# Pool projections and the first gate moved into the recurrence's block; sample outer product moved to VectorE; sample state stored later

## The chip, the core and the metric

The kernel runs on one core of one Trainium2 chip. A core has TensorE (matmuls, PE in the profile; its weight loads are PEld), VectorE (DVE), ScalarE (ACT), GpSimd (POOL) and SyncE (SP), which here issues every transfer between HBM and SBUF. The engines run side by side and wait for each other through semaphores. TensorE's clock is granted at one of two levels, 1.2 or 2.4 GHz; the profile gives it as 0.5 and 1.0. The metric is the device time of one execution in microseconds (us).

## What is computed

One decoder layer for 512 prompt rows and 8 sample rows: an adaptive layer norm, a combined projection `h @ w_in`, an RWKV-7 recurrence over its r, k, v columns, a pooling branch over four channel groups, a gated sum of both, an output projection, and a convolutional feed-forward part. What the change touches:

```python
proj = h @ w_in                      # columns: r | k | v | loras | pool (512) | gate_pool (1024) | gate_rwkv (1024)
# recurrence, per head and step
S = S * w_t - sa * (kk_t * a_t) + v_t * k_t          # sa = S @ kk_t ;  y = S @ r_t
# pool branch, groups g with windows 2, 4, 8, 16
diff   = (windowed mean of p_in) - p_in
mixed  = einsum(diff, pool_w) * pool_scale
y_pool = mixed @ w_branch_pool
merged = sigmoid(gate_pool) * y_pool + sigmoid(gate_rwkv) * y_rwkv
mod    = c @ ada_w + ada_b           # six modulation vectors; four of them are made beside the gates
```

## The kernel before

Activations lie transposed, channels on partitions. A weight block is 128 columns of a weight matrix (128x8x128 fp32, 512 KB; 256 KB for the pool branch). Each goes the same way: SyncE loads it into a slot of RAW (`w_load`, L218), ScalarE rounds it into Wh (`split`, L838 in the recurrence, L1625 behind it), VectorE subtracts for the rest Wl (`lo`, L976 and L1873), and TensorE runs three products per step (`kstep`, L231), 8 steps to a block. There are three slots in turn. Blocks are numbered: 26 to 29 are the pool projections, 30 to 45 the sixteen gates, 46 to 53 the pool branch's output blocks, 54 to 61 the rwkv branch's, 62 to 69 the output projection. In this text gate p is block 30+p; L numbers are lines of the kernel before.

Every engine works through its own list in the order in which the code is written. The list is cut into program blocks, and at the end of each all engines meet.

**The recurrence's block** has eight slots (c = 0 to 7), one for each pair of heads. A slot is a chain of small 64x64 matmuls, evictions and VectorE steps. In slots 0 to 6 `dense(n)` puts steps of the next slot's three projections between the links of that chain, 24 steps in all; slot 7 has none. After slot 7 TensorE still centres the last output (L630) and sums its squares (L634), then ScalarE and VectorE finish the group norm.

**The next program block** holds what this text is about. TensorE: transposes of the sample rows (L1379), four pool projections, with the 128x128 pool matmul `mix(g)` (L1372) of each group behind the next, then gates 0 to 15, each followed from p = 1 on by `ada_batch(p)`, then the pool branch's eight blocks (e = 0 to 7, 4 steps each), then the rwkv branch's eight (8 steps each). `ada_batch(p)` is two things: `ada_turn` (L1404), four small transposes of modulation rows that ScalarE has copied out, and `ada_rows` (L1397), 16 matmuls on each of two modulation weight blocks (AD, 512 KB, three buffers). The turns wait for ScalarE's copies (L1661) of the batch before.

ScalarE, for each gate p: the sigmoid out of PSUM, then `split_n` of block 33+p, which waits for that block's transfer, then `mixed` (where there is one), then the batch's `ada_mod` (L1655) and `ada_copy` (L1661).

SyncE, for p = 1 to 15: load block 33+p, then the modulation blocks 2p+1 and 2p+2. Modulation block n waits until `ada_rows(n - 3)` has freed its buffer; what stands behind it in SyncE's list waits with it. The first sample state transfers and small rows stand ahead of this loop.

VectorE: `pooled(g)` (window sums, L1892 to L1906), `mix_lo(g)` (L1910), a `lo` for each block, and between them the update of the sample state S0 (128x2048 operations at L1940 to L1955, two halves). GpSimd makes the outer product of v and k for it (TB, L2307).

The rwkv branch needs the prompt's x reloaded (XA, 2 MB) later; its load is issued once block 53 is done on TensorE, ahead of block 56's in SyncE's list. YG, the recurrence's result, is rounded by ScalarE (`ygh`, L1699) and VectorE (`ygl`, L2015); TensorE's block 54 waits for `ygl` k at its step k.

The lines that order SyncE and the modulation work before:

```python
for p in range(1, NG):                       # NG = 16, SyncE
    load(B_GATE + 3 + p)
    for n in (2 * p + 1, 2 * p + 2):
        if n < NA: load_ada(n)               # n >= 3 waits ada_used n + 2
...
def ada_batch(p):                            # TensorE
    if p >= 2: ada_turn(2 * (p - 2)), ada_turn(2 * (p - 2) + 1)
    if p <= NA // 2: ada_rows(2 * (p - 1)), ada_rows(2 * (p - 1) + 1)
```

Of the kernel before, what the change touches and what calls it, by code (L numbers as in the profile page):

```python
# [20 lines left out]
F32 = mybir.dt.float32  # L21
# [81 lines left out]
def slot_of(n):  # L103

    if n < B_POOL:
# [11 lines left out]
def build(nc, i, o):  # L117
    es = ExitStack()
    with es:
# [321 lines left out]
        with ExitStack() as sc:  # L441
# [39 lines left out]
            WK = sb("WK", [P, C], ctx=sc)  # L481
            I2 = CST[:, C_I2:C_I2 + C]
# [63 lines left out]
            def _(sp):  # L546
# [7 lines left out]
                def block_in(c, q):  # L554
                    w_load(sp, num(c, q), num(c, q) % 3, cols("in", W_COL[q] + c))
# [8 lines left out]
                for c in range(KT):  # L564
# [5 lines left out]
                    if c < KT - 1:  # L570
                        block_in(c + 1, K_)
                wkv_out(KT - 2)
                wkv_out(KT - 1)
                sp.wait_ge(S("wk_out"), 16 * KT)

            @block.tensor
            def _(pe):
# [5 lines left out]
                def project(n, pj, k0, k1):  # L583
                    c, q = divmod(n - B_RKV, 3)
                    if k0 == 0:
                        pe.wait_ge(S("w_lo"), n + 1)
                        if n >= B_RKV and q == K_:
                            pe.wait_ge(S("xs"), n)
                        elif n >= B_RKV and q == R_:
                            pe.wait_ge(S("alpha"), c + 1)  # L590
                            after(pe, "lnv", c - 1)
                        elif n >= B_RKV:
                            pe.wait_ge(S("ssm"), c + 1)
                    for k in range(k0, k1):
                        mm = kstep(pe, PJ[pj], n % 3, k, Hh, Hl, k, k == 0, k == KT - 1, nb)
# [31 lines left out]
                def center(c, nxt):  # L627
                    pe.wait_ge(S("yf"), c + 1)
                    pe.wait_ge(S("alpha"), c + 3) if nxt else pe.wait_ge(S("gte"), KT)
                    pe.matmul(PJ[1][:, 0, :], ctr, YF[:], start=True, stop=True).then_inc(S("mm_gn"), 1)  # L630

                def variance(c):
                    pe.wait_ge(S("yq"), c + 1)
                    pe.matmul(PJ[1][:, 1, :], bones, YQ, start=True, stop=True).then_inc(S("mm_gn"), 1)  # L634

                def slot(c):
# [3 lines left out]
                    def dense(n):  # L640
                        if not nxt:
                            return
# [146 lines left out]
                    for j in range(1, NJ):  # L789
# [10 lines left out]
                        if j == 3 and nxt:  # L800
                            gate(c + 1)
                        else:
                            dense(1)
# [18 lines left out]
                center(KT - 1, False)  # L822
                variance(KT - 1)

            @block.scalar
            def _(act):
# [6 lines left out]

                def split(n):
                    slot = n % 3
                    act.wait_ge(S(f"w_load{slot}"), 16 * (n // 3 + 1))
                    after(act, "prj", n - 2)
# [44 lines left out]
                def center(c):  # L882
                    act.wait_ge(S("mm_gn"), 2 * c + 1)
                    act.activation(YQ, PJ[1][:, 0, :], ACT.Square).then_inc(S("yq"), 1)
                    act.activation(YF[:], PJ[1][:, 0, :], ACT.Copy)

                def slot(c):
# [10 lines left out]
                    if nxt:  # L898
                        decays(c + 1)
                        split(num(c + 1, R_))  # L900
                        split(num(c + 1, V_))
                    for lv in range(1, LEVELS - 1):
# [8 lines left out]
                        if lv == 2:  # L911
# [3 lines left out]
                            if nxt:  # L915
                                shift(num(c + 1, K_), 0, mu(c + 1, K_))
                        if lv == 3 and nxt:
                            square(c + 1)
                        if lv == 3 and c + 2 < KT:
# [7 lines left out]
                    if nxt:  # L927
                        shift(num(c + 1, R_), 1, mu(c + 1, R_))
                    act.wait_ge(S("mm_w"), c + 1)
                    act.activation(W[:, 1::2, :, :].rearrange("p j s t -> p j (s t)"), B[1].rearrange("p (j t) -> p j t", j=4), ACT.Copy).then_inc(S("w_ev"), 1)  # L930
                    if nxt:
                        bonus(c + 1)
                        gates(c + 1)
                    act.wait_ge(S("mm_y"), c + 1)
# [34 lines left out]
                center(KT - 1)  # L969
                roots(KT + 2, slice(TN, TN + T), ("lnv", KT))  # L970

            @block.vector
            def _(dve):
                def lo(n):
                    dve.wait_ge(S("w_hi"), n + 1)
                    dve.tensor_tensor(Wl[:, n % 3], RAW[:, n % 3], Wh[:, n % 3].bitcast(F32), ALU.subtract).then_inc(S("w_lo"), 1)  # L976
# [71 lines left out]
                def slot(c):  # L1048
# [1310 lines left out]
```

## Time and profile before

| | us |
|---|---|
| median of 3 runs (1270.5 to 1271.72) | 1270.6 |
| the profiled execution's own time | 1269.56 |
| its span, first to last instruction | 1267.8 |
| TensorE busy in the span | 1137.2 (90%) |
| VectorE busy | 705.6 (56%) |
| ScalarE busy | 486.8 (38%) |
| GpSimd busy | 107.3 (8%) |

Durations and positions in this text are of that one profiled execution; positions are us from the span's start. A busy TensorE is not TensorE at its peak, and an idle engine costs nothing unless another waits for it. In a row of the trace, "[2.98 <-DVE GR L2019]" says that the engine stood idle for 2.98 us before the instruction, and which instruction ended that.

### The profile page before, as it was taken

What the parts mean: (1) busy time and instruction counts of PE and PEld (TensorE: products, weight loads), DVE (VectorE), ACT (ScalarE), POOL (GpSimd) and SP (SyncE); (2) the same over time, 40 slices, a digit from 0 to 9 for tenths busy, and PEclk for the clock granted to TensorE, in tenths of its full rate; (3) what the DMA queues carried; (4) which work ended last, traced back from release to release, by engine and by line L of the source; (5) the groups of instructions that cost most, each with busy time, mean ns of one, the idle gap of its engine ahead of it and who ended that gap; (6) DMA issues with size and microseconds to landing.
All of it is one profiled execution on the core that took longest, in us unless ns stands there. A gap on an engine that the chain in (4) does not pass through costs nothing.

```text
span 1267.8 us, 34796 instructions
## 1 busy us (share of the span) xinstructions
PE 1137.2 (90%) x15404; PEld 1034.9 (82%) x15404; DVE 705.6 (56%) x1126; ACT 486.8 (38%) x800; POOL 107.3 (8%) x153
## 2 busy tenths in 40 slices
PE   3967999999999997589999999789998999779995
PEld 1356888888888885489999999689998999779995
DVE  2134665666666755378712554866757665633226
ACT  0335533534445333333343323555343534422221
POOL 0000220211302202020000000500000000000000
PEclk9969999999999999699999999899999999989998
DMA  8330220220220100456895733133222222342321
GB/s 258 139 101 8 54 58 5 57 58 3 58 57 4 41 3 5 149 135 179 221 261 162 214 104 97 50 96 89 83 83 83 83 87 79 102 136 80 90 68 68
DMA packets 185119, 117.49 MB, mean 93 GB/s; under 512 B 6324, under 2 KB 177130, under 8 KB 184705
## 3 DMA queue, kind: packets, MB, share of 16 engines
q1 hardware_dynamic: 184993, 115.57, 31.1%
q8 instruction: 108, 1.77, 0.6%
q14 instruction: 18, 0.15, 0.0%
HBM read 108.40 MB, written 7.34 MB: 91 GB/s over the span
## 4 chain that ended last, share of the span: by engine, by line
PE 31%; DVE 9%; issue 8%; ACT 6%; DMA 2%; DVEq 1%; ACTq 0%; POOL 0%; SPq 0%; POOLq 0%
PE PJ L231 24%; PE PJ L223 4%; ACT Wh L1625 2%; ACT ACC L1823 2%; DVE ACC L2219 2%; DVE ACC L2220 1%; DVE ACC L2227 1%; PE BB L1397 1%; DVE ACC L2225 1%; DMA RAW<-in_w_in_dram 1%; ACT ACC L1821 1%; DVE Wl L1873 1%; DMA RAW<-in_w_branch_rwkv_dram 1%; ACT SFh L1830 1%; DVE DF L1906 1%
## 5 line engine op out<-in xcount | busy, mean ns | idle before, releaser
L231 PE MATMUL PJ<-Hh,Wh 128*128 128x260 f32 (+2 forms) x1184 | 263.6, 304 | 34.5 <-DVE Wl L1873 16.9
L231 PE MATMUL PJ<-Hh,Wl 128*128 128x260 f32 (+2 forms) x1184 | 242.5, 287 | 1.4 <-issue 1.4
L231 PE MATMUL PJ<-Hl,Wh 128*128 128x260 f32 (+2 forms) x1184 | 242.9, 287 | 0.0
L231 PEld LDWEIGHTS PJ<-Hh,Wh 128*128 128x128 f32 x1184 | 186.6, 192 | 55.8 <-issue 28.1
L1873 DVE TENSOR_TENSOR Wl<-RAW,Wh 128x1024 fp32r<-128x1024 f32 (+2 forms) x108 | 125.6, 1165 | 161.9 <-ACT Wh L1625 157.1
L231 PEld LDWEIGHTS PJ<-Hh,Wl 128*128 128x128 f32 x1184 | 187.1, 192 | 1.6 <-issue 1.6
L231 PEld LDWEIGHTS PJ<-Hl,Wh 128*128 128x128 f32 x1184 | 186.6, 192 | 0.0
L1625 ACT ACTIVATE Wh<-RAW 128x1024 fp32r<-128x1024 f32 (+2 forms) x112 | 113.2, 1014 | 148.6 <-PE PJ L231 99.9
L2219 DVE SCALAR_TENSOR_TENSOR ACC<-ACC,CP 128x512 f32<-128x512 f32 x88 | 66.1, 751 | 71.5 <-ACT ACC L1823 69.9
L1172 POOL TENSOR_TENSOR MO<-BP,CST 128x512 f32<-128x512 f32 x40 | 55.7, 1400 | 307.2 <-DVE KP L1055 250.4
L231 PE MATMUL PJ<-SFh,Wh 128*128 128x256 f32 (+1 forms) x308 | 64.4, 291 | 13.5 <-DVE Wl L1873 13.5
L231 PE MATMUL BB<-Hh,Wh 128*128 128x260 f32 x320 | 65.2, 285 | 0.3 <-DVE Wl L1873 0.3
L231 PE MATMUL BB<-Hl,Wh 128*128 128x260 f32 x320 | 64.5, 283 | 0.0
L231 PE MATMUL BB<-Hh,Wl 128*128 128x260 f32 x320 | 64.3, 283 | 0.0
L231 PE MATMUL PJ<-SFl,Wh 128*128 128x256 f32 (+1 forms) x308 | 62.9, 285 | 0.0
L231 PE MATMUL PJ<-SFh,Wl 128*128 128x256 f32 (+1 forms) x308 | 62.3, 284 | 0.0
L231 PEld LDWEIGHTS PJ<-SFh,Wh 128*128 128x128 f32 x308 | 48.3, 191 | 14.0 <-issue 13.6
L1830 ACT ACTIVATE SFh<-ACC 128x520 f32 (+1 forms) x22 | 14.0, 639 | 108.6 <-DVE ACC L2227 108.6
L231 PEld LDWEIGHTS BB<-Hh,Wh 128*128 128x128 f32 x320 | 49.2, 188 | 1.5 <-issue 1.2
L231 PEld LDWEIGHTS BB<-Hl,Wh 128*128 128x128 f32 x320 | 49.4, 189 | 0.0
L231 PEld LDWEIGHTS BB<-Hh,Wl 128*128 128x128 f32 x320 | 49.4, 188 | 0.0
L231 PEld LDWEIGHTS PJ<-SFl,Wh 128*128 128x128 f32 x308 | 48.5, 191 | 0.0
(365 smaller groups left out, 2146.8 us busy)
## 6 DMA issues: line engine op xcount, KB each, us to landing
RAW<-in_w_in_dram SPq DMA_DIRECT2D x46, 512.0 KB, 5.2
RAW<-in_ffn_up_dram SPq DMA_DIRECT2D x44, 512.0 KB, 3.8
AD<-in_ada_w_dram SPq DMA_DIRECT2D x21, 512.0 KB, 5.6
RAW<-in_ffn_down_dram SPq DMA_DIRECT2D x16, 512.0 KB, 4.0
RAW<-in_ada_w_dram SPq DMA_DIRECT2D x11, 512.0 KB, 5.7
RAW<-in_ada_w_dram SPq DMA_DIRECT2D x2, 2048.0 KB, 10.7
ACC<-in_ada_w_dram SPq DMA_DIRECT2D x2, 2048.0 KB, 13.6
RAW<-in_w_branch_rwkv_dram SPq DMA_DIRECT2D x8, 512.0 KB, 4.9
```

The source lines that it names most:

```text
L223: mm = pe.matmul(out, w[:, slot, kw, :], x[:, kx, c0:c0 + n], start=first and w is Wh and x is xh, stop=last and w is Wl)
L231: mm = pe.matmul(out[:, b, 0:nb[b]], w[:, slot, kw, :], x[:, kx, c0:c0 + nb[b]], start=first and w is Wh and x is xh, stop=last and w is Wl)
L1172: pool.tensor_tensor(MO[:, lv % 2], BP[:, :, 0, :], rows8(CST[:, C_OFF + C * lv:C_OFF + C * (lv + 1)]), ALU.mult).then_inc(S("mo"), 1)
L1397: mm = pe.matmul(B[2 + n % 2][32 * g:32 * g + 32, 0:P], CT[:, k, :], AD[n % 3][:, k, :], start=k < 4, stop=k >= 4, tile_position=(0, 32 * g))
L1625: act.activation(Wh[:, slot, 0:kn], RAW[:, slot, 0:kn], ACT.Copy).then_inc(S("w_hi"), 1)
L1821: act.activation(pu, ps, ACT.Copy)
L1823: ev = act.activation(pc, ps, ACT.Identity, bias=CP[:, 3, hf, r:r + 1], scale=CP[:, 2, hf, r:r + 1])
L1830: act.activation(dyn(SFh, 2 * m + r), CV[r][0], ACT.Copy).then_inc(S("sfh"), 1)
L1873: dve.tensor_tensor(Wl[:, slot, 0:kn], RAW[:, slot, 0:kn], Wh[:, slot, 0:kn].bitcast(F32), ALU.subtract).then_inc(S("w_lo"), 1)
L1906: dve.scalar_tensor_tensor(DF[:, T:TN], PS8[:], 1.0 / w, PN[:, g, PB + T:PB + TN], ALU.mult, ALU.subtract).then_inc(S("df"), 1)
L2219: dve.scalar_tensor_tensor(cv[:, 0:T], u[:, k:k + T], w, cv[:, 0:T], ALU.mult, ALU.add)
L2220: dve.scalar_tensor_tensor(cv[:, T:TN], st[:, :, k], w, cv[:, T:TN], ALU.mult, ALU.add).then_inc(S("cv"), 1)
```

## The change

Four things are moved.

1. Slot 7 of the recurrence now runs `dense` too, on pool blocks 26, 27 and 28 in place of a next slot's projections; pool block 29 and gate block 30 are projected around and behind the centring. Their splits, `lo`s, evictions to PN (four tiles laid over tiles that are free by then) and loads move with them, and blocks 32 and 33 are loaded there.
2. In the next program block TensorE begins with gate 1. `mix(0)` stands behind gate 1, `mix(1)` and `mix(2)` behind gate 2, `mix(3)` behind gate 3. The modulation batches move two gates later, `ada_batch(3)` being the first; the last two stand behind pool branch blocks e = 2 and 3. DF has two buffers, the mixes use two pairs of banks.
3. The outer product v k is made by VectorE in `renew`, one 128x2048 operation in each half; GpSimd's is gone.
4. The 2 MB store of the sample state stands behind SyncE's gate loop, ahead of pool branch block 50's load; before it stood at p = 10. On VectorE and ScalarE the rounding of YG stands at e = 4 to 7 in place of 3 to 6 and 2 to 5.

Cut to its core:

```diff
     def block_in(c, q):
-        w_load(sp, num(c, q), num(c, q) % 3, cols("in", W_COL[q] + c))
+        w_load(sp, num(c, q), num(c, q) % 3, cols("in", W_COL[q] + c if c < KT else 26 + q))
...
     def dense(n):
-        if not nxt:
-            return
         for st in range(done[0], done[0] + n):
...
     center(KT - 1, False)
+    project(B_POOL + 3, 1, 0, 2)
     variance(KT - 1)
+    project(B_POOL + 3, 1, 2, KT)
+    project(B_GATE, 0, 0, KT)
...
     for p in range(1, NG):
-        load(B_GATE + 3 + p)
+        load(B_GATE + 4 + p)
+        if p == 1:
+            sp.wait_ge(S("po"), 1)
+            sp.dma_start(o["pool_p"][0, 0], PO[0:PB, :]).then_inc(S("po_out"), 16)
+            sp.dma_start(o["pool_s"][0, :, PB - 1, :], PO[PB:PB + NS, :]).then_inc(S("po_out"), 16)
         for n in (2 * p + 1, 2 * p + 2):
             if n < NA:
                 load_ada(n)
...
-        if p == 10:
-            sp.wait_ge(S("s_new"), 1)
-            sp.dma_start(o["wkv_s"][0]...).then_inc(S("out"), 16)
-    for n in range(B_GATE + 3 + NG, B_OUT):
+    sp.dma_start(o["wkv_s"][0]...).then_inc(S("out"), 16)
+    for n in range(B_GATE + 4 + NG, B_OUT):
         load(n)
...
     def ada_batch(p):
-        if p >= 2:
+        if p >= 4:
             for n in range(2):
-                ada_turn(2 * (p - 2) + n)
-        if p <= NA // 2:
+                ada_turn(2 * (p - 4) + n)
+        if p <= NA // 2 + 2:
             for n in range(2):
-                ada_rows(2 * (p - 1) + n)
+                ada_rows(2 * (p - 3) + n)
...
-    if h == 0:
-        dve.wait_ge(S("vk"), 1)
-    step(dve.tensor_tensor(vals(S0, h), vals(S0, h), vals(TB, h), ALU.add))
+    step(dve.tensor_tensor(TA[:], VEC[:, VV, HV * h:HV * h + HV].unsqueeze(2)..., row(VK), ALU.mult))
+    stepped_all()
+    step(dve.tensor_tensor(vals(S0, h), vals(S0, h), TA[:], ALU.add))
...
-        if 3 <= e < 7:
-            for c in range(2 * (e - 3), 2 * (e - 3) + 2):
+        if 4 <= e:
+            for c in range(2 * (e - 4), 2 * (e - 4) + 2):
                 dve.wait_ge(S("ygh"), c + 1)
                 dve.tensor_tensor(YGl[:, c, :], YG[:, c, :], YGh[:, c, :].bitcast(F32), ALU.subtract)
```

**SyncE's list at the first modulation loads.** RAW<-in_w_in is a weight block (L218), the AD tiles and RAW<-in_ada_w are modulation blocks. Before, from modulation block 0 on; the weight rows are blocks 34, 35 and 36:

```order
L1286 DMA RAW<-in_ada_w_dram 128x8x128
L1286 DMA AD1_8101<-in_ada_w_dram 128x8x128
L1286 DMA AD2_8102<-in_ada_w_dram 128x8x128
L218 DMA RAW<-in_w_in_dram 128x8x128 [waits w_lo]
L1286 DMA RAW<-in_ada_w_dram 128x8x128 [waits ada_used]
L1286 DMA AD1_8101<-in_ada_w_dram 128x8x128 [waits ada_used]
L218 DMA RAW<-in_w_in_dram 128x8x128 [waits w_lo]
L1286 DMA AD2_8102<-in_ada_w_dram 128x8x128 [waits ada_used]
L1286 DMA RAW<-in_ada_w_dram 128x8x128 [waits ada_used]
L218 DMA RAW<-in_w_in_dram 128x8x128 [waits w_lo]
```

And now; the weight rows are blocks 35, 36 and 37:

```order
L1319 DMA RAW<-in_ada_w_dram 128x8x128
L1319 DMA AD1_8410<-in_ada_w_dram 128x8x128
L1319 DMA AD2_8411<-in_ada_w_dram 128x8x128
L218 DMA RAW<-in_w_in_dram 128x8x128 [waits w_lo]
L1336 DMA out_pool_p_dram<-PO_8401 15x512 [waits po]
L1337 DMA out_pool_s_dram<-PO_8401 8x512
L1319 DMA RAW<-in_ada_w_dram 128x8x128 [waits ada_used]
L1319 DMA AD1_8410<-in_ada_w_dram 128x8x128 [waits ada_used]
L218 DMA RAW<-in_w_in_dram 128x8x128 [waits w_lo]
L1319 DMA AD2_8411<-in_ada_w_dram 128x8x128 [waits ada_used]
L1319 DMA RAW<-in_ada_w_dram 128x8x128 [waits ada_used]
L218 DMA RAW<-in_w_in_dram 128x8x128 [waits w_lo]
```

The same pair of modulation loads (3 and 4, which wait for `ada_rows(0)` and `(1)`) stood ahead of block 35 and now stands ahead of block 36, while those rows have moved from behind gate 1 to behind gate 3.

**VectorE's list behind the pool branch's last window sum.** Wl is a `lo`, MXl a `mix_lo`, TA and S0 the sample state's work. Before, from `mix_lo(2)` on:

```order
L1910 TENSOR_TENSOR MXl_8104<-MF_8091,MXh_8103 128x520 [waits mxh]
L1873 TENSOR_TENSOR Wl<-RAW,Wh 128x1024 [waits w_hi]
L1910 TENSOR_TENSOR MXl_8104<-MF_8091,MXh_8103 128x520 [waits mxh]
L1873 TENSOR_TENSOR Wl<-RAW,Wh 128x1024 [waits w_hi,ld_vec,ld_s]
L1940 TENSOR_TENSOR TA_8095<-S0_8092,VEC_8096 128x2048
L1942 TENSOR_REDUCE SMP<-TA_8095 128x32 [waits rs_]
L1873 TENSOR_TENSOR Wl<-RAW,Wh 128x1024 [waits w_hi,rs_]
```

And now:

```order
L1928 TENSOR_TENSOR MXl_8413<-MF_8399,MXh_8412 128x520 [waits mxh]
L1889 TENSOR_TENSOR Wl<-RAW,Wh 128x1024 [waits w_hi]
L1928 TENSOR_TENSOR MXl_8413<-MF_8399,MXh_8412 128x520 [waits mxh]
L1961 TENSOR_TENSOR TA_8404<-S0_8402,VEC_8405 128x2048 [waits ld_vec,ld_s]
L1963 TENSOR_REDUCE SMP<-TA_8404 128x32 [waits rs_]
L1967 TENSOR_TENSOR S0_8402<-S0_8402,VEC_8405 128x2048 [waits rs_]
L1968 TENSOR_TENSOR TA_8404<-SMP,VEC_8405 128x2048
L1889 TENSOR_TENSOR Wl<-RAW,Wh 128x1024 [waits w_hi,rs_]
```

The `lo` that stood between `mix_lo(3)` and the state's first operation is gone, and the next one (block 35's, which gate 5 needs) has four operations of the state ahead of it.

## Rows read from the trace of the kernel before

**Rows 1.** Busy time by stage: stretch and length, each engine, clock, DMA

```profile
core 0: us, PE busy (x) PEld busy (x) DVE busy (x) ACT busy (x) POOL busy (x), PEclk, DMA share, GB/s
425.20:475.00 49.80, 49.08 (x1164) 41.87 (x1166) 32.60 (x49) 21.58 (x37) 9.59 (x12) 1.00 0.05 12
475.00:512.20 37.20, 26.34 (x996) 21.19 (x992) 19.98 (x34) 12.34 (x20) 8.12 (x11) 0.95 0.02 5
512.20:529.20 17.00, 6.04 (x14) 2.14 (x12) 4.29 (x8) 6.74 (x9) 0.00 (x0) 0.50 0.34 88
529.20:569.70 40.50, 36.60 (x262) 35.57 (x263) 27.87 (x39) 15.71 (x24) 7.06 (x1) 0.92 0.63 186
569.70:705.50 135.80, 135.40 (x1498) 131.26 (x1498) 71.36 (x65) 48.35 (x117) 0.00 (x0) 1.00 0.70 195
```

**Rows 2.** Timeline, centring to gate 1: start, duration, engine, line, operation, [idle before <-releaser]

```profile
512.22 2.07 PE L630 MATMUL PJ<-YF,CTR 128*128 128x512 f32 x2
...
523.02 1.88 PE L1379 MATMUL BB<-CST,SMP 128*48 128x128 f32 x8 [5.97 <-PEq L441]
529.20 0.81 PE L231 MATMUL PJ<-Hh,Wh 128*128 128x264 f32 x2 [4.30 <-DVE Wl L1873]
...
539.38 7.03 DVE L1906 SCALAR_TENSOR_TENSOR DF<-PS,PN 128x8 f32<-128x8 f32 x1
...
568.20 1.04 PE L1372 MATMUL BB<-DF,PW 128*128 128x260 f32 x4
569.08 0.60 PE L1433 MATMUL BB<-CST,PN 128*23 128x128 f32 x4
```

**Rows 3.** Groups by line of the stretch 425 to 475: busy, mean ns | idle before

```profile
L580 PE MATMUL PJ<-SM,CST 128*128 128x260 f32 x8 | 2.3, 407 | 0.0
```

**Rows 4.** Timeline: rows of batch 1, turns of batch 2, ScalarE's split of block 35

```profile
575.79 0.62 PE L1397 MATMUL BB<-AD,CT 128*32 128x128 f32 x16
582.17 0.51 PE L1404 MATMUL BB<-CST,UO 128*128 128x9 f32 x4
...
584.11 1.06 ACT L1625 ACTIVATE Wh<-RAW 128x1024 fp32r<-128x1024 f32 x1 [1.13 <-DMA RAW<-in_w_in_dram]
```

**Rows 5.** Timeline around the store of the sample state: SyncE, ScalarE, TensorE

```profile
642.86 1.15 SPq L1314 DMA_DIRECT2D out_wkv_s_dram<-S  x1
...
654.24 1.06 ACT L1625 ACTIVATE Wh<-RAW 128x1024 fp32r<-128x1024 f32 x1 [5.45 <-DMA RAW<-in_w_in_dram]
...
655.84 0.61 PE L1404 MATMUL BB<-CST,UO 128*128 128x9 f32 x4 [0.37 <-ACT UO L1661]
656.38 1.32 PE L1397 MATMUL BB<-AD,CT 128*32 128x128 f32 x32
```

**Rows 6.** Timeline of VectorE and ScalarE: last window sum, a `mixed`, a state operation

```profile
562.40 0.71 DVE L1892 TENSOR_TENSOR WS<-PN 128x526 f32<-128x526 f32 x1 [1.39 <-ACT PN L1647]
...
566.68 0.17 DVE L1906 SCALAR_TENSOR_TENSOR DF<-PS,PN 128x8 f32<-128x8 f32 x1
...
569.85 0.84 ACT L1634 ACTIVATE MF<-BB,PV 128x260 f32<-128x260 f32 x2
570.72 0.64 ACT L1637 ACTIVATE MXh<-MF 128x520 fp32r<-128x520 f32 x1
...
573.14 2.28 DVE L1940 TENSOR_TENSOR TA<-S,VEC 128x2048 f32<-128x2048 f32 x1
```

**Rows 7.** Timeline: the load of XA, the split of block 56, the stall behind it

```profile
705.52 0.37 SPq L1322 DMA_DIRECT2D XA<-in_x_prompt_dram  x1
...
716.90 1.06 ACT L1625 ACTIVATE Wh<-RAW 128x1024 fp32r<-128x1024 f32 x1 [13.12 <-DMA RAW<-in_w_branch_rwkv_dram]
...
719.97 0.53 PE L231 MATMUL PJ<-Hh,Wh 128*128 128x260 f32 x2 [2.98 <-DVE GR L2019]
```

**Rows 8.** Busy time and clock of one of the us behind that stall

```profile
721.00:722.00 1.00, 1.00 (x6) 1.00 (x6) 1.00 (x2) 1.00 (x2) 0.00 (x0) 0.50 0.89 303
```

**Rows 9.** The page's DMA issues: count, KB each, median us from issue to landing

```profile
RAW<-in_w_in_dram SPq DMA_DIRECT2D x46, 512.0 KB, 5.2
```

More of the change, by code:

```diff
@@ L481, in build @@
             WK = sb("WK", [P, C], ctx=sc)
+            PN = [place(n, [P, PB + TN], over) for n, over in (("PN0", "SW"), ("PN1", "WL"), ("PN3", "A2"))]
+            PN.insert(2, place("PN2", [P, PB + TN], "A2", PB + TN + 1))
             I2 = CST[:, C_I2:C_I2 + C]
@@ L569, in _ @@
                         wkv_out(c - 2)
-                    if c < KT - 1:
-                        block_in(c + 1, K_)
+                    block_in(c + 1, K_)
+                block_in(KT, R_)
+                block_in(KT, V_)
                 wkv_out(KT - 2)
+                for n in range(B_POOL + 3, B_POOL + 6):
+                    w_load(sp, n, slot_of(n), cols("in", 26 + n - B_POOL), ring=2 if n < B_POOL + 5 else 5)
+                w_load(sp, B_GATE + 2, slot_of(B_GATE + 2), cols("in", 32))
                 wkv_out(KT - 1)
+                w_load(sp, B_GATE + 3, slot_of(B_GATE + 3), cols("in", 33))
                 sp.wait_ge(S("wk_out"), 16 * KT)
@@ L933, in slot @@
                         gates(c + 1)
+                    else:
+                        split(B_POOL + 3)
                     act.wait_ge(S("mm_y"), c + 1)
@@ L969, in _ @@
                 center(KT - 1)
+                split(B_GATE)
+                pooled(2)
                 roots(KT + 2, slice(TN, TN + T), ("lnv", KT))
+                pooled(3)
+                split(B_GATE + 1)
             @block.vector
@@ L1298, in _ @@
                 sp.dma_start(RKB[:, 2, :], i["gn_b"][0].rearrange("(h d) -> h d", h=H).unsqueeze(0).to_broadcast([NS, H, HD])).then_inc(S("ld_rk"), 16)
-                for n in range(B_GATE, B_GATE + 4):
-                    load(n)
                 for n in range(3):
@@ L1369, in mix @@
                 pe.wait_ge(S("df"), g + 1)
-                after(pe, "mf", g)
+                after(pe, "mf", g if g != 2 else 0)
                 for b in range(2):
-                    mm = pe.matmul(B[2 + b][:, 0:260], PW[:, g, :], DF[:, 260 * b:260 * b + 260], start=True, stop=True)
+                    mm = pe.matmul(B[MIX_B[g] + b][:, 0:260], PW[:, g, :], DF[g % 2][:, 260 * b:260 * b + 260], start=True, stop=True)
                 mm.then_inc(S("mm_mix"), 1)
@@ L1380, in _ @@
                 mm.then_inc(S("t_vt"), 1)
-                for q in range(NPOOL):
-                    n = B_POOL + q
-                    pe.wait_ge(S("w_lo"), n + 1)
-                    after(pe, "pn", q - 1)
-                    for k in range(KT):
-                        mm = kstep(pe, PJ[q % 2], slot_of(n), k, Hh, Hl, k, k == 0, k == KT - 1)
-                    mm.then_inc(S("prj"), 1)
-                    if q > 0:
-                        mix(pe, q - 1)
                 def ada_rows(n):
@@ L1637, in mixed @@
                     act.activation(MXh[:, g, :], MF[:], ACT.Copy).then_inc(S("mxh"), 1)
-                for n in range(B_POOL, B_POOL + 3):
-                    split_n(n)
                 act.wait_ge(S("t_vt"), 1)
@@ L1644, in _ @@
                 v.then_inc(S("vt"), 1)
[L1645 to L1650 removed]
+                split_n(B_GATE + 2)
                 def ada_mod(n):
```

214 lines of the change are left out of this document (114 added, 100 removed).

## The prediction

> **What bounds the kernel now.** I read the busy time by stage first. TensorE is the bound nearly everywhere: in slot 6 of the recurrence it is busy 49.1 of 49.8 us, and from gate 1 to the end of the pool branch 135.4 of 135.8 [rows 1]. Between these lie three stages in which it isn't: slot 7 (26.3 of 37.2), the centring and the change of program block (6.0 of 17.0, all of it at the lower clock, 0.50) and the pool projections (36.6 of 40.5) [rows 1]. The timeline of TensorE names the waits: 5.97 us for the end of the program block, 4.30 us for the first weight block behind it, and the first pool difference, whose last 8-column VectorE operation takes 7.03 us while GpSimd makes the outer product [rows 2]. So there is time to be had between 475 and 570. Then I read the stage behind it, which has none to give, for what keeps it full: each transfer must be there before ScalarE comes to it.
>
> **Part 1, the projections in the recurrence's block: ahead by 29 us.** A block is 8 steps, 5.76 us from the rows of batch 1 to the turns behind gate 2 (582.17 - 576.41) [rows 4]; I use 5.8, 0.73 a step. Slot 7 gets 24 steps, as slot 6 has them. Slot 6 also has three pair products of the next slot (1.1 each, [rows 3] has two of the three) and two lora products (about 1.3 in all); without them slot 7 is 49.8 - 3.4 - 1.3 = 45.1 us. It is now PE-bound, so its old idle time is gone. It can't well be under 37.2 + 17.4 - 10.9 (all its idle time) = 43.7, nor over 49.8. Centring then starts at 475.0 + 45.1 = 520.1; I call this C. Behind it, at full clock: 1.1 centre (half of the 2.07 at the lower clock, [rows 2]), 1.5, 1.1, 4.4 and 5.8 for two steps, squares, six steps and gate 0. The group norm's chain on ScalarE and VectorE hides under them. Then 0.5 for the change of block and 0.95 for the transposes (1.88 at the lower clock [rows 2]); no transfer is waited for, since blocks 29 to 33 were loaded in the block before. Gate 1 starts at C + 15.4 = 535.5 in place of 569.7, but with 4 x 1.04 + 0.60 = 4.8 us of mixes and transposes [rows 2] still to do. Ahead: 34.2 - 4.8 = 29.4 us.
>
> **Part 2, gates 1 to 3: 3.4 us back.** Gate 1, mix 0, transposes, gate 2, mixes 1 and 2, gate 3 end at C + 36.8. But block 35's load stands behind the 2 MB state, block 34, the small rows and three modulation blocks, 4.75 MB from C + 16.5 on. At 310 GB/s (from the 2 MB store to the landing of the block behind it, with 1 MB in front: 3.5 MB in 11.4 us [rows 5]) it lands near C + 32. ScalarE waits for it ahead of `mixed(1)`; then come 1.5 [rows 6] for that, 0.7 `mix_lo(1)`, and window sum 3 behind it on VectorE, 4.45 (562.40 to 566.85) [rows 6]. So mix 3 starts at C + 40.2 rather than C + 36.8. With it and the rows of batch 3 (1.1) this stage ends at C + 42.4 = 562.5.
>
> **Part 3, the modulation batches: the cost.** SyncE's list and TensorE's have been shifted by different amounts. Before, the pair of modulation loads in front of block 33+p's load waited for the rows of batch p-1. Now the pair in front of block 33+p's load waits for the rows of batch p. ScalarE takes batch p's copies only behind the split of block 33+p, and TensorE's batch p+1 begins with turns that wait for these copies. That is a ring: rows of p, two modulation loads and the block's load, split, copies, turns and rows of p+1. Its length can be read. From the end of the rows to the landing of the block behind two modulation blocks: 584.11 - 576.41 = 7.7 us [rows 4]. From a landing that comes late to the end of the next rows: 654.24 to 657.70 = 3.46 us, the one place before where ScalarE's copies held TensorE, released there by the store's delay [rows 5]. Sum 11.2 us a batch, where TensorE's own work is 5.8 + 1.5 = 7.3. TensorE idles 3.8 us of each; before, the slack of a whole batch hid all of it.
>
> Counted from the rows of batch 3 at 562.5:
> - to 4: 11.2, and `mixed(3)` in front of the copies (1.5, less 0.4 without `ada_mod`): 12.3.
> - to 5: gate 5 needs block 35's `lo`, which on VectorE stands behind `mix_lo(3)` and four state operations: 7.7 + 1.0 + 1.5 + 0.7 + 4 x 2.28 [rows 6] + 1.2 = 21.2 from batch 3, so 8.9 behind batch 4; then 5.8 and 1.5: 16.2.
> - to 13: 8 x 11.2 = 89.6. The outer product's two operations (2 x 2.28 on VectorE) lie under these waits and cost nothing; without them, up to 0.7 at gate 6.
> - to 17: 4 x 10.4 = 41.6, since the blocks loaded here are 256 KB and split faster. Of these the last two hold pool branch blocks of only 2.9 us.
> - to 18: block 50's load stands behind one modulation block and the 2 MB store, 9.6 us by the same 310 GB/s, plus 3.1: 12.7. Before, the store cost TensorE 0.37 [rows 5]; the pool branch's short blocks don't hide it.
> - blocks e = 3 to 7 and the last turns: 15.8.
>
> The pool branch ends at 562.5 + 172.4 + 15.8 = 750.7, against 705.5 [rows 1]: 45 us later, the 29 of part 1 included.
>
> **Part 4, the rwkv branch: 7 us.** XA's load is issued as the pool branch ends (705.52), block 56's behind it is split at 716.90, TensorE gets to block 56 at 719.97 after a stall of 2.98 and then has the lower clock [rows 7, 8]. Now `ygl(6)` and `ygl(7)` stand behind block 56's `lo` on VectorE, and `ygh` behind its split on ScalarE. So block 54 stops at its step 6 until about 14.3 us past the pool branch's end, and block 55 is still to come: 14.3 + 2 steps at the lower clock 2.9 + 5.9 = 23.1, where it was 14.5, plus the 1.8 that the lower clock cost behind that stall. Cost: 7 us.
>
> **The clock: 5 us.** After idle times of about 4 us TensorE ran at 0.50 for some 3.4 us [rows 2, 8]. The ring has an idle time of 3.8 in each of 14 batches. If the clock falls there, turns and rows (1.5 us) take half as long again, 0.75 each; the gate that follows is hidden in the ring. I take half of them: 5, between 0 and 10.5.
>
> The Trainium skill ("TensorE: Matmul & The Clock Gate", HAM oscillation) tells of a kernel in which each tile's wait for a transfer made every next tile start at the lower clock. By that rule the upper end, 10.5, would hold, and 5 us more than forecast. No run here shows it yet.
>
> **Sum.** 1269.6 of the profiled execution + 45 + 7 + 5 = 1326.6, in terms of the median (1.0 higher) about **1327 us**.
>
> **Rivals.**
> - Faster: the ring closes faster than TensorE's own 7.3 us. Then the idle times stay away, part 1 survives, and what is left is 3.4 + 7 + some 6 of VectorE and the store: 1270.6 - 29.4 + 16.4 = **1258**. Decides: the landing would have to come 3.9 us after the rows (7.3 - 3.46). For: nothing in the rows; against: one 512 KB block alone takes 5.2 [rows 9], and two stand in front of it. 5%, and 1% for another fast way. That half of this gain is eaten and the time comes out level: 2%.
> - The ring is shorter: the queue is empty when its loads come, and each takes only the median 5.2 us of a block [rows 9]. The last of the three is issued about 1.0 behind the rows, so it lands at 6.2 in place of 7.7: 14 x 1.5 = 21 less, **1306**, and 1301 if the clock costs nothing. For: TensorE waits, and nothing else is in the queue. Against: nothing else was in it at 576 either, and three blocks share its rate. 13%. [...]
> - The change doesn't do what it says in slot 7: the steps stretch the chain instead of filling it, to 49.8 or more: 5 us on top, **1332**; with the clock falling in every batch, 1338. 14%.
> - The forecast, 1313 to 1332: 65%.
>
> **Chances and range.** Faster by over 0.2% 6%, within 0.2% (about what a measurement of this kernel can tell from no change) 2%, slower 92%. The range is 1300 to 1342: from the short ring without loss by the clock to slot 7 and the clock at their upper ends and some 4 us beyond, for stops in gates 4 to 6 that I may have missed.
>
> **What would show it.** Right: slot 7 about 45 us, full; ScalarE's split in the gates ended by a transfer each time, TensorE's turns by ScalarE's copy with 3 to 4 us of idle time, batches 11 us apart; one stop inside block 54. Wrong: batches 7.3 us apart, or stops that end in `lo` (VectorE) rather than in the copy.

## The result, and the profile after the change

The changed kernel takes **1333.2 us** (median of 4 runs, 1328.2 to 1338.8) where the kernel before took 1270.6 beside it (4 runs, 1267.9 to 1271.7): 1.050 times as long, 95% interval 1.045 to 1.054. The prediction was 1327, range 1300 to 1342. The profiled execution took 1333.15; its rows follow. Line numbers are those of the changed kernel; for those that matter here: rows of a batch L1416 (before L1397), turns L1423 (L1404), split L1647 (L1625), copies L1675 (L1661), `lo` L1889 (L1873), mixes L1402 (L1372), `ygl` L2034 (L2015).

From the page, its span, TensorE's busy time, and TensorE and its clock in 40 slices:

```profile
span 1331.4 us, 34799 instructions
...
PE 1161.4 (87%) x15404; PEld 1055.2 (79%) x15404; DVE 701.2 (53%) x1131; ACT 485.7 (36%) x800; POOL 100.0 (8%) x152
...
PE   4958999999999999868786879978999999959996
...
PEclk9978999999999999968888789989999999979998
```

Slices 19 to 24 read 9 in both lines before (90% or more). They now read 6 to 8. The busy time by stage answers [rows 1]: slot 6, slot 7, centring to gate 1, gates 1 to 3, batches 4 to 18, the rest of the pool branch, the rwkv branch and what follows.

```profile
core 0: us, PE busy (x) PEld busy (x) DVE busy (x) ACT busy (x) POOL busy (x), PEclk, DMA share, GB/s
426.40:476.20 49.80, 49.08 (x1164) 41.90 (x1165) 33.75 (x50) 22.54 (x38) 9.61 (x12) 1.00 0.16 45
476.20:524.50 48.30, 45.02 (x1140) 39.23 (x1137) 24.00 (x37) 16.40 (x25) 8.19 (x11) 1.00 0.17 47
524.50:539.40 14.90, 14.57 (x113) 13.36 (x109) 5.95 (x13) 8.14 (x11) 0.00 (x0) 1.00 0.14 38
539.40:569.90 30.50, 24.20 (x199) 22.41 (x197) 16.84 (x36) 13.37 (x21) 0.00 (x0) 0.89 0.58 176
569.90:747.10 177.20, 128.77 (x1189) 120.08 (x1189) 62.69 (x49) 34.90 (x95) 0.00 (x0) 0.81 0.49 140
747.10:764.40 17.30, 17.30 (x138) 17.26 (x135) 9.46 (x14) 7.15 (x13) 0.00 (x0) 0.90 0.21 61
764.40:850.00 85.60, 76.22 (x625) 75.87 (x624) 37.02 (x54) 24.32 (x33) 0.00 (x0) 0.94 0.45 137
```

Gate 1 starts at 539.4 instead of 569.7: part 1 did its work. Then batches 4 to 18 take 177.2 us, of which TensorE idles 48.4, and DMA is busy half of the time, less than the 0.70 before. So neither TensorE nor the transfers' rate is what this stage waits for. The waits of TensorE in that stretch (engine, tile and line that waited, what ended it: total, times, longest):

```profile
PE BB L1423 <- ACT UO L1675: 36.3, 13, 6.4
PE PJ L231 <- DVE Wl L1889: 8.0, 1, 8.0
PE BB L1423 <- ACT MF L1656: 4.2, 1, 4.2
```

The turns wait 13 times for ScalarE's copies. One turn of the ring, in the timeline of TensorE, SyncE and ScalarE (start, duration, engine, line, operation, [idle before <-releaser]):

```profile
610.91 1.10 PE L1416 MATMUL BB<-AD,CT 128*32 128x128 f32 x16
611.20 0.37 SPq L1319 DMA_DIRECT2D RAW<-in_ada_w_dram  x1
...
612.05 1.40 SPq L1319 DMA_DIRECT2D AD<-in_ada_w_dram  x1
...
613.50 0.58 SPq L218 DMA_DIRECT2D RAW<-in_w_in_dram  x1
...
620.48 1.06 ACT L1647 ACTIVATE Wh<-RAW 128x1024 fp32r<-128x1024 f32 x1 [10.17 <-DMA RAW<-in_w_in_dram]
621.45 0.41 ACT L1669 ACTIVATE MOD<-BB,PV 128x9 f32<-128x9 f32 x2
...
621.75 0.44 ACT L1675 ACTIVATE UO<-BB 128x128 f32<-128x128 f32 x2
...
622.08 1.02 PE L1423 MATMUL BB<-CST,UO 128*128 128x9 f32 x4 [3.26 <-ACT UO L1675]
```

The reader can follow the dependence downwards. The rows end at 612.0; the two modulation loads are issued as each half of them ends, block 39's load behind them; it lands at 620.5 and only then ScalarE splits, copies, and lets the turns go. It is the chain of [rows 4] with the slack of one batch gone.

VectorE from `mix_lo(3)` to block 35's `lo`, behind which gate 5 waited its 7.98 us:

```profile
579.81 0.70 DVE L1928 TENSOR_TENSOR MXl<-MF,MXh 128x520 fp32r<-128x520 f32 x1 [11.99 <-ACT MXh L1659]
580.43 2.28 DVE L1961 TENSOR_TENSOR TA<-S,VEC 128x2048 f32<-128x2048 f32 x1
...
589.60 1.23 DVE L1889 TENSOR_TENSOR Wl<-RAW,Wh 128x1024 fp32r<-128x1024 f32 x1
```

And the rwkv branch, where XA's load, block 56's behind it, its split and the stop inside block 54 answer [rows 7]:

```profile
764.37 0.37 SPq L1350 DMA_DIRECT2D XA<-in_x_prompt_dram  x1
...
764.78 8.26 SPq L218 DMA_DIRECT2D RAW<-in_w_branch_rwkv_dram  x3
...
775.03 1.06 ACT L1647 ACTIVATE Wh<-RAW 128x1024 fp32r<-128x1024 f32 x1 [11.35 <-DMA RAW<-in_w_branch_rwkv_dram]
...
778.01 0.80 PE L231 MATMUL PJ<-Hh,Wh 128*128 128x260 f32 x2 [9.38 <-DVE Hl L2034]
```

### The profile page after: what moved, and what is told of

Read it like the earlier page. It is cut to its first block, busy times and chain, and to the rows that moved or that the text cites. A ratio compares the mean times of both kernels' runs of the same rounds, so it can differ in the third digit from the quotient of the medians.

```text
span 1331.4 us, 34799 instructions
## 1 busy us (share of the span) xinstructions
PE 1161.4 (87%) x15404; PEld 1055.2 (79%) x15404; DVE 701.2 (53%) x1131; ACT 485.7 (36%) x800; POOL 100.0 (8%) x152
## 4 chain that ended last, share of the span: by engine, by line
PE 25%; issue 9%; DVE 9%; DMA 7%; ACT 7%; SPq 2%; DVEq 1%; ACTq 0%; POOL 0%; POOLq 0%
PE PJ L231 17%; DMA RAW<-in_w_in_dram 4%; PE PJ L223 4%; DMA RAW<-in_w_branch_pool_dram 2%; ACT Wh L1647 2%; ACT ACC L1839 2%; DVE ACC L2238 2%; PE BB L1416 2%; DVE ACC L2239 1%; DVE ACC L2246 1%; DVE ACC L2244 1%; ACT ACC L1837 1%; SPq L1319 1%; DVE Wl L1889 1%; PE BB L1423 1%
## 5 line engine op out<-in xcount | busy, mean ns | idle before, releaser
L231 PE MATMUL PJ<-Hh,Wh 128*128 128x260 f32 (+1 forms) x1184 | 270.0, 310 | 46.6 <-DVE Wl L1889 21.6
L231 PEld LDWEIGHTS PJ<-Hh,Wh 128*128 128x128 f32 x1184 | 190.1, 195 | 71.0 <-issue 33.6
L231 PE MATMUL PJ<-Hl,Wh 128*128 128x260 f32 (+1 forms) x1184 | 245.3, 289 | 0.0
L231 PE MATMUL PJ<-Hh,Wl 128*128 128x260 f32 (+1 forms) x1184 | 244.4, 288 | 0.5 <-issue 0.5
L1889 DVE TENSOR_TENSOR Wl<-RAW,Wh 128x1024 fp32r<-128x1024 f32 (+2 forms) x102 | 118.3, 1162 | 205.4 <-ACT Wh L1647 200.5
L1647 ACT ACTIVATE Wh<-RAW 128x1024 fp32r<-128x1024 f32 (+2 forms) x106 | 106.9, 1012 | 269.3 <-PE PJ L231 108.9
L231 PEld LDWEIGHTS PJ<-Hl,Wh 128*128 128x128 f32 x1184 | 189.6, 195 | 0.0
```

The source lines that it names most:

```text
L231: mm = pe.matmul(out[:, b, 0:nb[b]], w[:, slot, kw, :], x[:, kx, c0:c0 + nb[b]], start=first and w is Wh and x is xh, stop=last and w is Wl)
L1647: act.activation(Wh[:, slot, 0:kn], RAW[:, slot, 0:kn], ACT.Copy).then_inc(S("w_hi"), 1)
L1889: dve.tensor_tensor(Wl[:, slot, 0:kn], RAW[:, slot, 0:kn], Wh[:, slot, 0:kn].bitcast(F32), ALU.subtract).then_inc(S("w_lo"), 1)
```

## The experiments

The theory is the ring. Its rivals are that the time goes to something the change did beside it (VectorE's outer product, the state work, the later start of the batches), or that the loads are limited by total traffic, so that their order is of no use. Times of "before" beside each kernel were 1268.6 to 1271.8.

**1. ScalarE's copies ahead of the split.** One link of the ring is opened; SyncE's loads stay as the change has them.

```diff
-                    split_n(B_GATE + 3 + p)
+                    if p < 3:
+                        split_n(B_GATE + 3 + p)
...
                         ada_batch(p)
+                        split_n(B_GATE + 3 + p)
...
-                    split_n(B_PB + 3 + e)
                     if e < 4:
                         ada_batch(NG + e)
+                    split_n(B_PB + 3 + e)
```

> The changed kernel, with ScalarE's mods and copies of batch p put ahead of the split of block 33+p (gates 3 to 15 and pool blocks e = 0 to 3). SyncE's list is untouched, so the block still lands some 8 us behind the rows. Ring theory: the turns no longer wait for the landing, batches come 7.3 us apart as before; positions then are batch 5 at 589, batch 15 at 663, pool branch end near 700 in place of 764.4, time 1262 to 1280, about 1269. Rival (transfers or VectorE are the bound, the waits would merely move to another place): batches stay 10 us or more apart, TensorE waits for Wl or for the modulation blocks instead, time above 1310.

Measured: 1268.8 (10 runs, 1261.6 to 1272.9), 0.999 of before (0.996 to 1.002). TensorE's waits between 524 and 790:

```profile
PE PJ L231 <- DVE Hl L2036: 9.8, 1, 9.8
PE BB L1402 <- DVE DF L1926: 6.6, 1, 6.6
PE BB L1423 <- ACT UO L1675: 3.9, 1, 3.9
PE PJ L231 <- DVE Wl L1891: 2.7, 1, 2.7
PE BB L1416 <- DMA RAW<-in_ada_w_dram: 0.5, 1, 0.5
```

64 us came back by the order of two calls in ScalarE's list, and the batches are 7.3 us apart again (turns of batches 6 to 13 from 596.59 to 647.84). Of the 13 waits for copies one is left, the store's. The others are the single stops that the change also made; they are taken up below.

**2. The ring opened at SyncE instead.**

```diff
-                    for n in (2 * p + 1, 2 * p + 2):
-                        if n < NA:
+                    for n in (2 * p - 1, 2 * p):
+                        if n >= 3:
                             load_ada(n)
...
                     load(n)
+                    if n == B_GATE + 4 + NG:
+                        load_ada(NA - 1)
```

> The changed kernel, with SyncE's modulation loads moved one iteration back: iteration p loads modulation blocks 2p-1 and 2p, so that the pair ahead of block 33+p's load waits for the rows of batch p-1, as before the change. ScalarE's and TensorE's lists are untouched. Ring theory: same cure from the other end, time 1262 to 1280, within 4 us of the kernel with the copies first. Rival (order of the loads doesn't matter, total traffic does): above 1310.

Measured: 1270.8 (10 runs, 1267.9 to 1272.6), ratio 1.001 (0.998 to 1.004). Blocks now land just as ScalarE comes to them (its waits at two of them, at 604.14 and 611.90, are 0.66 and 1.10 us where they were some 10). Two edits on two engines, each opening another link, give the same time. The traffic is the same in both, so the rival of total traffic falls.

**3. The ring put into the kernel before.** Only SyncE's loop is changed.

```diff
                 for p in range(1, NG):
-                    load(B_GATE + 3 + p)
                     for n in (2 * p + 1, 2 * p + 2):
                         if n < NA:
                             load_ada(n)
+                    load(B_GATE + 3 + p)
```

> The kernel before, with nothing changed but SyncE's loop: the two modulation loads of iteration p stand ahead of the load of block 33+p, so that they wait for the rows of batch p and the block waits with them. Ring theory: 14 batches grow from 7.3 to 11.2 or 11.5 us, the store adds some 6, time 1315 to 1340, about 1330; ScalarE's splits end with a transfer, TensorE's turns with ScalarE's copy. Rival (the loss in the changed kernel comes from VectorE's outer product, from the moved state work or from the later start of the batches): 1268 to 1280.

Measured: 1322.1 (4 runs, 1316.9 to 1324.9), ratio 1.040 (1.036 to 1.045): 52 us slower than before, without any other part of the change. TensorE's waits between 560 and 760:

```profile
PE BB L1404 <- ACT UO L1661: 27.7, 14, 4.3
PE BB L1404 <- issue: 2.9, 1, 2.9
```

From the turns at 609.3 to those at 699.2 eight batches take 11.2 us each. The other parts of the change aren't needed for the loss; experiments 1 and 2 show that they don't make it either.

**4. The ring made one transfer shorter.**

```diff
-                    load(B_GATE + 4 + p)
...
-                    for n in (2 * p + 1, 2 * p + 2):
-                        if n < NA:
-                            load_ada(n)
+                    load_ada(2 * p + 1)
+                    load(B_GATE + 5 + p)
+                    if 2 * p + 2 < NA:
+                        load_ada(2 * p + 2)
```

> The changed kernel, with the load of block 33+p standing between the two modulation loads that wait for the rows of batch p, in place of behind both. The ring is the same, but one transfer shorter. If the ring's length is the transfers' (rows to landing 6.8 to 8.5 us for three 512 KB loads), two loads land near 5.5 us behind the rows and each of 13 batches is 2.0 to 2.5 us shorter: about 1304 (1298 to 1312). If the wait is a fixed latency that one transfer more or less doesn't change: 1329 or more. If one 512 KB transfer and its predecessor cost in proportion to bytes alone (a third of 7.9 = 2.6 off): 1299.

Measured: 1300.8 (5 runs, 1295.1 to 1302.5), ratio 1.026. SyncE's issues and the split that waits for them; the rows in question run from 603.0 to 604.9:

```profile
604.08 0.37 SPq L1319 DMA_DIRECT2D RAW<-in_ada_w_dram  x1
604.49 1.37 SPq L218 DMA_DIRECT2D RAW<-in_w_in_dram  x1
...
610.50 1.06 ACT L1648 ACTIVATE Wh<-RAW 128x1024 fp32r<-128x1024 f32 x1 [7.45 <-DMA RAW<-in_w_in_dram]
```

From the rows' end to the landing it is 5.6 us here, and 5.7 in the mean of ten batches (4.9 to 6.3), where it was 7.6. These 1.9 us have two parts. From the issue of the block's own load to its landing it is 5.8 in the mean, where it was 6.6, so 0.8 is the landing itself. The other 1.1 is the issue: the load now waits for only half of the rows and stands behind one modulation load, and SyncE issues it as the rows end (604.49 against their end at 604.9), where the changed kernel issued it 1.0 later in the mean (613.50 against 612.0 in the turn shown above). A batch takes 9.1 where it took 11.6 (batches 6 to 13: turns from 602.45 to 666.27, against 609.71 to 690.98); the last 0.5 of this lies in turns and rows, which were slow in fewer batches. So the ring's length follows the loads that stand in it, their wait and issue as much as their bytes.

**5. The outer product on VectorE, alone in the kernel before.**

```diff
-                    if h == 0:
-                        dve.wait_ge(S("vk"), 1)
-                    step(dve.tensor_tensor(vals(S0, h), vals(S0, h), vals(TB, h), ALU.add))
+                    step(dve.tensor_tensor(TA[:], VEC[:, VV, HV * h:HV * h + HV].unsqueeze(2)..., row(VK), ALU.mult))
+                    stepped_all()
+                    step(dve.tensor_tensor(vals(S0, h), vals(S0, h), TA[:], ALU.add))
...
-                pool.tensor_tensor(TB[:], ...).then_inc(S("vk"), 1)
```

> The kernel before, with the sample outer product made by VectorE in two 128x2048 operations (2.28 us each) and GpSimd's one operation gone. If GpSimd's operation is what stretched the 8-column operation to 7.03 us and if VectorE has room in the gates, the time falls by 4 to 6 us: 1264.5 to 1266.5. Rival: the 7 us come from another cause, no change or up to 4.6 us slower (VectorE's added work met by TensorE).

Measured: 1264.9 (12 runs, 1259.3 to 1272.7) against 1269.7 (29 runs), ratio 0.997 (0.9945 to 0.9997), so 4 to 5 us, though the interval nearly reaches no change. The trace says where: the first group's 8-column VectorE operation, which took 7.03 us, and the first mix, which waited 3.89 for it [rows 2]:

```profile
536.26 0.17 DVE L1906 SCALAR_TENSOR_TENSOR DF<-PS,PN 128x8 f32<-128x8 f32 x1
...
539.38 1.04 PE L1372 MATMUL BB<-DF,PW 128*128 128x260 f32 x4
```

The first mix has no wait and the full clock (1.04 us, against 2.07 in the kernel before), and from the transposes to mix 3 it is 5.5 us shorter (519.81 to 559.51, against 523.02 to 568.20). GpSimd's one operation in that stage took 7.06 us [rows 1], and the 8-column operation lasted as long. The Trainium skill ("SBUF — State Buffer", Who interferes with whom) has the second of two such operations blocked until the first has ended; by that rule, the trace agrees. VectorE's two added operations cost TensorE next to nothing: from mix 3 to XA's load it is 137.6 us (559.51 to 697.13), against 137.3 before. This part of the change is a small gain in itself.

**6. YG's rounding ahead of its neighbours, in the changed kernel.**

```diff
                     if e < 4:
+                        split_n(B_PB + 3 + e)
                         ada_batch(NG + e)
                     else:
...
                             act.activation(YGh[:, c, :], ...).then_inc(S("ygh"), 1)
+                        split_n(B_PB + 3 + e)
```

On VectorE `lo` moves behind `ygl` likewise.

> The changed kernel, with only the rounding of YG moved ahead of its neighbours at e = 4 to 7: ygh ahead of the split on ScalarE, ygl ahead of lo on VectorE. Theory: the stop of 9.38 us inside block 54 goes and only the 3 us that block 56 itself costs TensorE (as before the change) come in its place, so 6 to 8 us back: 1325 to 1327. Rival: the stop moves whole to block 56 (the load of XA in front of it is the limit), time 1331 to 1334.

Measured: 1319.7 (4 runs, 1318.0 to 1326.4), 5 us below the theory's range. The trace divides the 13 that it gained: from XA's issue to the end of the span it is 559.5 us (1318.2 - 758.66) where it was 567.0 (1331.4 - 764.37), 7.5 us from the edit, and the stop in block 54 is a stop of 2.81 at block 56. The other 5.7 lie ahead of XA, where the edit has not reached yet: the turns have the lower clock in fewer batches (3 after batch 4, against 6). Nothing in the edit explains these, so the expectation was missed by something that this run doesn't settle; the changed kernel's own four runs spread over 10.6 us.

**7. Block 35's `lo` ahead of the state operations, in the changed kernel** (each later `lo` moves up one place).

```diff
                 mix_lo(3)
+                lo_n(B_GATE + 5)
...
                 read(SA, 0, VKK)
                 decay(0)
-                lo_n(B_GATE + 5)
+                lo_n(B_GATE + 6)
                 renew(0)
```

> The changed kernel, with block 35's lo ahead of the first four state operations on VectorE, and each later lo one place earlier between the state operations. Theory: gate 5's wait of 7.98 us for lo goes, the interval from batch 4 to 5 shrinks from 18.0 to the ring's 11.5, nothing else changes: 1325.5 to 1328. Rival: the state operations now hold up later gates or the ring eats the gain, time 1331 to 1336.

Measured: 1325.4 (4 runs, 1324.0 to 1327.4), ratio 1.045. Turns of batch 4 to turns of batch 5: 10.8 us (580.70 to 591.49), before the edit 19.3 (580.05 to 599.38). The order of VectorE's list was this term's cause, and the outer product had no part in it.

**8. Everything mended**: edits 1, 2, 6 and 7 together, the store back at p = 10, and `mixed(1)` ahead of the split of block 35.

```diff
                     elif p == 2:
                         mixed(1)
+                        split_n(B_GATE + 3 + p)
                         mixed(2)
```

> The changed kernel with every wait that was found mended: SyncE's modulation loads one iteration back and ScalarE's copies ahead of the split (no ring), mixed(1) ahead of split(35), YG's rounding ahead of split and lo, block 35's lo ahead of the state operations, the state's store back at p = 10. From the kernel with the copies first (1268.8), whose trace has four waits on TensorE: 6.64 for the window sum of mix 3 goes, 3.88 behind the store goes, of 9.79 in block 54 some 3 stay, 2.67 for block 35's lo goes: 20 us less, 1249 (1243 to 1256), faster than both kernels. Rival: the waits are laid over one another or the transfers become the bound (1.5 MB in each 7.3 us plus the store), 1258 to 1266.

Measured: **1245.0** (5 runs, 1240.2 to 1246.9), ratio 0.981 (0.978 to 0.984). The stages of gates 1 to 3 and of all that follows up to the rwkv branch:

```profile
538.10:563.00 24.90, 23.82 (x207) 22.48 (x208) 17.75 (x42) 14.77 (x25) 0.00 (x0) 1.00 0.79 236
563.00:690.00 127.00, 125.43 (x1391) 121.08 (x1390) 74.43 (x67) 45.81 (x108) 0.00 (x0) 1.00 0.77 219
```

TensorE is full and has the full clock, as in [rows 1], only that the stage starts earlier. What the change gained ahead is now kept.

**9 to 11. Two of the mends taken back one by one, and one more made**, on one chip. In 9 the store stands where the change put it. In 10 the split of block 35 stands ahead of `mixed(1)` again. In 11 XA's load stands behind block 56's.

```diff
-                    if n == B_RB + 1:
+                    if n == B_RB + 2:
                         sp.wait_ge(S("prj"), B_RB)
                         sp.dma_start(XA[:], ...)
```

> The fully mended kernel, but with the state's 2 MB store left where the change put it, behind SyncE's gate loop and ahead of block 50's load. The prediction put this term at 12.7 for the last interval, 2.3 more than its neighbours' 10.4, beside the ring; the kernels without the ring showed waits of 3.88 and 5.51 us there. Theory: 3.5 to 6 us slower than the fully mended kernel (1245.0), 1248.5 to 1251. Rival: with the other waits gone the pool branch's blocks are ahead of need and the store is hidden, 1244 to 1246.

> The fully mended kernel, but with ScalarE's split of block 35 left ahead of mixed(1), as the change has it. The split waits for a transfer behind the 2 MB state, block 34 and three modulation blocks; mixed(1), the last window sum and mix 3 wait with it. Theory (part 2 of the prediction): the 5.9 us between the two waits at mix 3 (6.64 and 0.76) come back, and perhaps a clock loss of 1 to 2 us: 1250 to 1253. Rival: the later gates take up the time and nothing is lost, 1245 to 1247.

> The fully mended kernel, with the load of XA (2 MB, waits for the end of the pool branch) behind block 56's load in place of ahead of it. The wait of 2.79 us at block 56 goes, block 57's load comes behind XA, some 11 us after the pool branch's end and 17 before its use: 1.5 to 3.5 us faster than the fully mended kernel, 1241.5 to 1243.5. Rival: the wait moves to block 57, no change.

| | us | ratio to before | TensorE's wait in question |
|---|---|---|---|
| 9, store late | 1249.4 (6 runs) | 0.984 (0.981 to 0.987) | 5.62 at modulation rows |
| 10, split of block 35 first | 1251.9 (5) | 0.985 (0.982 to 0.988) | 6.29 at mix 3 |
| 11, XA behind block 56 | **1242.2** (6) | 0.976 (0.974 to 0.979) | 2.79 at block 56, gone |

In 9 and 10 the waits are these:

```profile
669.49 0.87 PE L1418 MATMUL BB<-AD,CT 128*32 128x128 f32 x12 [5.62 <-DMA AD<-in_ada_w_dram]
...
564.40 2.07 PE L1405 MATMUL BB<-DF,PW 128*128 128x260 f32 x4 [6.29 <-DVE DF L1930]
```

Kernels 9 and 10 still have XA ahead of block 56, so some 2.8 of their distance to 11 is that. What is left is 4.4 us for the store and 6.9 for the split, which is what was expected of each. By the medians alone the store's term isn't certain: its six runs spread over 12 us. The profiled executions say the same from inside: XA's load is issued at 681.77 in kernel 8, at 687.55 in 9 and at 688.44 in 10, so 5.8 and 6.7 us later. Kernel 11 is the fastest of all: 29.6 us below before, beside it.

## Why the prediction was right, point by point

The prediction had the sign, the cause and nearly the size. Its sum was 57 us over before's profiled execution (45 + 7 + 5); measured were 63.6 (1333.15 - 1269.56), of which 58.9 are ahead of XA's load and 4.7 behind it. (Its last step is rounded down: 1326.6 and 1.0 are 1327.6.)

| step | forecast | measured |
|---|---|---|
| ahead of slot 7, against before | 0 | +1.2 |
| slot 7 | 45.1 | 48.3 |
| centring to gate 1 | 15.4 | 14.9 |
| gate 1 to the rows of batch 3 | 27.0 | 30.5 |
| batch 3 to 4, 4 to 5 | 12.3, 16.2 | 13.0, 18.0 |
| 5 to 13 (8 batches) | 89.6 | 91.8 |
| 13 to 17, 17 to 18 | 41.6, 12.7 | 40.5, 13.9 |
| rest of the pool branch | 15.8 | 17.3 |
| pool branch's end | 750.7 | 764.4 |
| behind XA's load, against before | +7 | +4.7 |
| clock | +5 | in the rows above |

**The ring: right, and shown.** Rows to landing took 7.6 in the mean of ten batches (6.8 to 8.5) where the prediction read 7.7 from a single place, [rows 4]. From a landing to the next rows' end it was 3.2 to 4.5, by the clock, for 3.46. Experiments 1 and 2 took the ring away at two links, experiment 3 made it out of nothing, experiment 4 shortened it by taking one load out. The rival of the short ring (6.2 us, 1306) and that of a fast one fall. The Trainium skill ("DMA: Bandwidth & Descriptors", Anatomy of one DMA) has a formula for one transfer that GpSimd issues, 2.0 us plus its bytes over 436 GB/s. Put to these three of SyncE's together it gives 5.6 us by estimate; the trace has 7.6, and decides.

**Slot 7: the step that failed.** The prediction wrote that it "is now PE-bound, so its old idle time is gone". TensorE's busy time in slot 7 is 45.02 us, the forecast's 45.1. But 3.3 us of idle time stayed. The waits of TensorE in slot 7:

```profile
PE PJ L231 <- issue: 0.9, 1, 0.9
PE BB L687 <- DVE MO L1088: 0.8, 1, 0.8
PE BB L678 <- DVE KP L1085: 0.6, 1, 0.6
PE BB L712 <- DVE TT L1094: 0.4, 1, 0.4
...
PE BB L803 <- DVE SS L1136: 0.3, 1, 0.3
```

Slot 6 has 0.7 us of idle time with as many steps of dense work (49.80 - 49.08). What it has besides is what the prediction took off as plain busy time: the two lora products stand right ahead of L678 and L687 and fill the waits there. Slot 7 has none (`if nxt: lora(...)`). The rows of slot 6, then of slot 7:

```profile
428.40 0.48 PE L621 MATMUL PJ<-TWA,WL 64*128 64x260 f32 x1
...
429.04 0.27 PE L678 MATMUL BB<-CST,BK 64*64 64x64 f32 x2
...
478.67 0.27 PE L678 MATMUL BB<-CST,BK 64*64 64x64 f32 x2 [0.55 <-DVE KP L1085]
...
480.60 1.09 PE L687 MATMUL BB<-CST,MO 64*64 64x64 f32 x30 [0.76 <-DVE MO L1088]
```

The two waits are 1.3 us together, and the prediction had taken off 1.3 for these products. Filling a chain with the right amount of work didn't mean that it stands at each wait: the first step of `dense` comes behind both. About half of the slot's idle time lies in its first 9.8 us (9.80 - 8.06). In time, the rival of a stretched slot (49.8) was thus right by two thirds. Whether steps placed at the slot's start would take these waits was not tried.

**Part 2: the cause right, 3.5 short.** Block 35's split came at C + 34.1 for C + 32 (C is the start of centring, 524.5). From there to mix 3 it was 7.6 us, and the prediction's terms for it make 7.7; as written they end at C + 39.7, and its C + 40.2 holds 0.5 without a source. Measured was C + 41.7. Behind the wait of 6.30 us that followed, mix 3 and most of the rows of batch 3 ran at the lower clock (mix 3: 2.07 us for 1.04). Experiment 10 prices the place at 6.9 by the medians, 6.7 by the traces.

**Gate 5: right, 1.8 short.** `mixed(3)` waited for block 36's split (577.32), so that the four state operations began at 580.4; experiment 7 gave the 8 us back.

**The store: right, 1.2 short.** 13.9 for 12.7 in the ring, and 4 to 6 us without a ring (experiment 9).

**The rwkv branch: right place, 2 us too dear.** The stop came where it was put, 9.38 us inside block 54, and 4.7 us of it showed in the end. Experiment 6 gave 7.5 back and ended 2.8 us quicker behind XA than the kernel before; why that tail is shorter than before's was not tested.

**The clock: 5 us forecast, 6.3 read, and the nearness is partly luck.** Turns and rows together took 34.2 us in batches 4 to 18, against 1.86 each in [rows 5]. But that row was itself partly at the lower clock: in batches 9, 12, 14 and 15, all at the full one, they took 1.62. Against that the loss is 9.9 us, of which the 3.46 of each period already held some 3.6 (15 times 0.24). And a batch with all of it at the lower clock took 2.88, so it lost 1.26 and not the 0.75 of the prediction. The first block behind batch 18 was slow too, which is most of the 1.5 us that the rest of the pool branch took over its forecast. The turns ran at the lower clock in 7 of 15 batches (0.92 to 1.02 us for 0.51 to 0.61). The Trainium skill ("TensorE: Matmul & The Clock Gate", HAM oscillation) has every tile of its example start low after its wait; here about half of the batches did, with waits of 0.6 to 6.4 us before 14 of them. TensorE's whole busy time in that stretch is 128.8 us where experiment 1 has 104.4 for the same work. The gates' part of these 24 us lies under the transfers and costs nothing; only the part in turns and rows stands in the ring.

The clock wasn't tested by itself. It is read from rows, and experiment 6 hints that it moves the time by some 5 us between kernels with the same ring.

**Part 1 was a gain.** That is what the result hides: gate 1 started 30 us earlier, and once ring and stops were gone, the kernel came out 24 us ahead of before (experiment 8). Four or five of these may be the outer product's (experiment 5); part 1 was not timed alone.

## What to carry to other kernels

When work is moved along one engine's list, write down for each load what it waits for and what stands behind it in its queue, and count how many periods lie between that wait and the first use of what is queued behind. Here that count fell from one to none, because the rows moved two gates and the loads only one, and every period paid the latency of three transfers. The sign of it in a profile is an engine that waits for the same copy in each period while the DMA share falls. The cure can be at either link that was tried: a copy that needs nothing of the load was put ahead of the split that does, or the loads were issued a period earlier.

## What the runs showed of the hardware

- The last of three 512 KB loads issued one behind the other landed 7.6 us (mean of ten) behind the rows that released the first two, and 6.6 behind its own issue. With one load ahead of it instead of two it was 5.7 and 5.8 (experiment 4), its issue falling on the rows' end.
- Idle times of 0.6 to 6.4 us ahead of 14 of 15 batches left the turns at the lower clock in 7 of them, behind the longer ones rather than the shorter, but not strictly: after 3.92 us the turns still ran fast and the rows behind them slow (657.28), after 2.38 us all were slow (634.48). The mean granted clock of the stretch was 0.81; for the same work it was 0.98 in experiment 1, where two waits are left, and 1.00 in experiment 8.
- A small VectorE operation took 7.03 us while GpSimd's large one ran, and 0.17 without it.
